# Scan inputs of the second mixer as 128-row products through a DRAM scratch, values as a feature tile, modulation sums by picked rows

### Which function is being tuned?

```python
def second_block(x, c, w_mod, b_mod, norm1_w, w_in, ...):
    c_act = jax.nn.silu(c)
    mod = (c_act @ w_mod[l] + b_mod[l])[:, None, :]          # 1024 x 6144 matrix, one row
    sh1, sc1, g1, sh2, sc2, g2 = jnp.split(mod, N_MOD, axis=-1)
    h = _rms(x, norm1_w[l]) * (1 + sc1) + sh1
    proj = h @ w_in[l]                                        # 1024 -> 512 + 512 + 128 + 128
    u, q, k, v = jnp.split(proj, [...], axis=-1)
    y_ssm = _s5(u, ...)                                       # 32 groups of 16 channels, 64 complex states
    y_attn = _swa_sink(q, k, v, rel_bias, sinks[l])           # window of 128, 8 query and 2 key heads
    mixed = jnp.concatenate([_rms(y_ssm, ...), _rms(y_attn, ...)], axis=-1)
    x = x + g1 * (mixed @ w_out[l])
    h2 = _rms(x, norm2_w[l]) * (1 + sc2) + sh2
    x = x + g2 * _conv_ffn(h2, ...)

def _s5(u, ...):          # s_t = a * s_(t-1) + B u_t  (complex, per group), y_t = Re(C s_t) + d * u_t
    ...                   # then z = gelu(y), z * sigmoid(z @ w_glu + b_glu)
```

### What was edited?

1. Modulation: the 48 one-column products become 16 products of 384 columns, whose weight operand holds one column of ones among zeros, so that each lands on a row of its own in one bank; three transposes bring the sums back. VectorE does seven steps in an up chunk and five in a down chunk instead of four and three, and all modulation is finished within the FFN.
2. The powers (18 operations), the lifted C (30) and the cosines and sines move into the FFN; GpSimd's operations for them move to VectorE.
3. The weight chunk that was rounded last before the boundary is rounded in two halves, one ahead of the norm's root and one behind the boundary. The explicit clearing of semaphores with its barrier goes; the barrier that ends a block stays.
4. Scan inputs: the powers are written to a DRAM scratch and read back with (step, channel) on the 128 partitions; the projected u is written and read back likewise, a write and four reads for each pair of tiles. One product of 128 rows then does what four of 32 rows did. u and the output bank are held step by step instead of chunk by chunk.
5. Values are a feature tile like the others (24 products of 512 columns), followed by four transposes. The lag weights are made right after the second projection chunk. The table of relative biases goes out from 128 partitions instead of 8.

```diff
-    EARLY = 6
-    AT_END = 10
-    UP, DOWN = 4, 3
-
-    def __init__(self, k, io, sb, ctx, pr, mods, keep_sem):
+    PLAN = (7,) * HALF + (5,) * KT + (0,) * 3 + (7,) * (HALF - 3) + (5,) * KT
+    GROUP = 4
+
+    def __init__(self, k, io, sb, ctx, pr, mods):
         self.k, self.w, self.mods, self.pr = k, io["w_mod"], mods, pr
         self.slots = sb("mod_w", [P, 2, KT // 2 * self.W], ctx=ctx)
         self.acc = sb("mod_acc", [P, self.KEPT, self.W], ctx=ctx)
         self.c = sb("mod_c", [P, KT], ctx=ctx)
-        self.ready, self.step, self.early = k.sem("mod_c_ready"), k.sem("mod_step"), k.sem("mod_early")
-        self.reduced = keep_sem("mod_reduced")
+        self.pick = sb("mod_pick", [P, 64], ctx=ctx)
...
+        self.summed_at = self.turn_of(8 * self.N) + 1
...
+    def set_picks(self, dve):
+
+        dve.memset(self.pick[:, :], 0.0).then_inc(self.picks, 1)
+        dve.wait_ge(self.picks, 1)
+        dve.memset(self.pick[:, 32:33], 1.0).then_inc(self.picks, 1)
...
-    def reduce(self, pe, c):
-        pe.wait_ge(self.step, 8 * (c + 1))
-        if c == self.EARLY:
-            pe.wait_ge(self.early, 1)
-        for t in range(3):
-            mm = pe.matmul(self.k.bank[7][:, 3 * c + t:3 * c + t + 1], self.acc[:, c % self.KEPT, P * t:P * t + P],
-                           self.k.ones[:, 0:1], start=True, stop=True)
+        self.at = upto
+
+    def reduce(self, pe, m):
+
+        pe.wait_ge(self.step, 8 * self.GROUP * (m + 1))
+        for q in range(self.GROUP):
+            mm = pe.matmul(self.k.bank[7][32 * q:32 * q + 32, 0:self.W], self.pick[:, 32 - m:64 - m],
+                           self.acc[:, (self.GROUP * m + q) % self.KEPT, :], start=(m == 0), stop=(m == 3))
         mm.then_inc(self.reduced, 1)
 
-    def reduce_after(self, pe, turn):
-
-        for c in range(self.AT_END):
-            if turn == (self.turn_of(8 * (c + 1)) + 2 if c < self.EARLY else HALF + KT + 3 + 2 * (c - self.EARLY)):
-                self.reduce(pe, c)
-
-    def finish_early(self, dve):
-        dve.wait_ge(self.reduced, self.EARLY)
-        dve.tensor_tensor(self.mods[:, 0:16], self.k.bank[7][:, 0:16], self.pr("b_mod")[:, 0:16], ALU.add)\
-            .then_inc(self.early, 1)
-
-    def finish(self, dve):
-        dve.wait_ge(self.reduced, self.N)
-        return dve.tensor_tensor(self.mods[:, 16:48], self.k.bank[7][:, 16:48], self.pr("b_mod")[:, 16:48], ALU.add)
+    def pe_after(self, pe, turn):
+
+        for m in range(4):
+            if turn == self.turn_of(8 * self.GROUP * (m + 1)) + 1:
+                if m == 0:
+                    pe.wait_ge(self.picks, 2)
+                self.reduce(pe, m)
+        if turn == self.summed_at + 1:
+            pe.wait_ge(self.copied, 1)
+            for t in range(3):
+                mm = pe.transpose(self.k.bank[7][:, P * t:P * t + P], self.acc[:, 0, P * t:P * t + P], self.k.ident)
+            mm.then_inc(self.turned, 1)
+
+    def dve_after(self, dve, chain, turn):
+
+        if turn == self.summed_at:
+            dve.wait_ge(self.reduced, 4)
+            dve.tensor_copy(self.acc[:, 0, :], self.k.bank[7][:, 0:self.W]).then_inc(self.copied, 1)
+        if turn == self.summed_at + 1:
+            dve.wait_ge(self.turned, 1)
+            chain.link(dve.tensor_tensor(
+                self.mods[:, :].rearrange("p (m q t) -> p m q t", m=4, q=4),
+                self.k.bank[7][:, 0:self.W].rearrange("p (t q r) -> p r q t", t=3, q=4)[:, 0:4, :, :],
+                self.pr("b_mod").rearrange("p (m q t) -> p m q t", m=4, q=4), ALU.add))
+            for n, norm in ((1, "norm1"), (4, "norm2")):
+                scale = self.mods[:, 8 * n:8 * n + 8]
+                ins = dve.scalar_tensor_tensor(out=scale, in0=scale, scalar=1.0, in1=self.pr(norm), op0=ALU.add,
+                                               op1=ALU.mult)
+            ins.then_inc(self.done, 1)
...
+        b_scratch = nc.dram_tensor("b_scratch", (2, P, 2 * TS, 2 * P), F, kind="Internal").ap()
+        u_scratch = nc.dram_tensor("u_scratch", (2, 2, P, S), F, kind="Internal").ap()
+        BESIDE_POWERS, BESIDE_LIFTS = (19, 20, 21), (26, 27, 28, 29)
+        POWERS, LIFTS = 6 * (TS - 1), 6 * (TS + 1)
...
+        def border_round(act, half, sem):
+
+            part = slice(CW // 2 * half, CW // 2 * half + CW // 2)
+            if half == 0:
+                act.wait_ge(k.w_loaded[(IN2 + 1) % 2], 16 * ((IN2 + 1) // 2 + 1))
+                act.wait_ge(k.w_used, IN2)
+            act.activation(k.whi[:, (IN2 + 1) % 2, part], k.raw[:, (IN2 + 1) % 2, part], ACT.Copy).then_inc(sem, 1)
+
+        def border_rest(dve, half, hi_sem, hi, lo_sem):
+
+            part = slice(CW // 2 * half, CW // 2 * half + CW // 2)
+            dve.wait_ge(hi_sem, hi)
+            dve.tensor_tensor(k.wlo[:, (IN2 + 1) % 2, part], k.raw[:, (IN2 + 1) % 2, part],
+                              k.whi[:, (IN2 + 1) % 2, part].bitcast(F), ALU.subtract).then_inc(lo_sem, 1)
...
-                for n in range(GU, IN2 + 4):
+                sp.dma_start(time[:, :], io["time"]).then_inc(time_in, 16)
+                for n in range(GU, IN2 + 3):
                     load_chunk(sp, k, n % 2, ffn.source(n) if n < IN2 else io["w_in2"][IN2_AT[n - IN2]], after_lo=n - 1)
                     for half in range(2, 2 * modulation.N):
-                        if modulation.turn_of(4 * (half - 1)) == n - GU - 4:
+                        if modulation.turn_of(4 * (half - 1)) == n - GU - 3:
                             modulation.load(sp, half)
+                    if GU + 24 <= n < GU + 32:
+                        pair, q = divmod(n - GU - 24, 4)
+                        sp.wait_ge(powered, POWERS)
+                        rows = slice(32 * q, 32 * q + 32)
+                        sp.dma_start(b_scratch[pair, rows, :, :],
+                                     powers[rows, :, :, 2 * pair:2 * pair + 2, :]
+                                     .rearrange("p m a b n -> p (m a) (b n)")).then_inc(b_out, 16)
+                    if n == GU + 24:
+                        sp.dma_start(ssm_c[:, :, :, :], io["ssm_c"].rearrange("p (a t n) -> p a t n", a=2, t=16))\
+                            .then_inc(c_in, 16)
...
-                pool.wait_ge(a_moved, 2)
-                pool.wait_ge(b_in, 16)
-                for n in range(1, TS):
-                    was, now = (powers[:, m, :, :, :].rearrange("p a t n -> p a (t n)") for m in (n - 1, n))
-                    for a, op in ((0, ALU.subtract), (1, ALU.add)):
-                        tt(twist[:, 0, :], was[:, 0, :], a_rows[:, a, :], ALU.mult)
-                        tt(twist[:, 1, :], was[:, 1, :], a_rows[:, 1 - a, :], ALU.mult)
-                        tt(now[:, a, :], twist[:, 0, :], twist[:, 1, :], op)
+                pool.sem_inc(cols_made, 1)
...
                     for j in range(KT):
+                        if half == 0 or j < KT - 1:
+                            ffn.act_weights(act, ffn.down_chunk(half, j) + 2)
                         if half == 1:
-                            if j == 0:
-                                act.preload_act_table_set("natural_log_exp_and_others")
                             act.wait_ge(ffn.added, KT + j + 1)
                             r3.act_square(act, k, x[:, j, :], j)
-                        if half == 0 or j < KT - 1:
-                            ffn.act_weights(act, ffn.down_chunk(half, j) + 2)
+                            if j == 0:
+                                act.wait_ge(time_in, 16)
+                                act.wait_ge(col_den, 2)
+                                turns(0)
+                                turns(1)
+                            if j in (1, 2):
+                                turns(j + 1)
+                            if 2 <= j < 6:
+                                sines(j - 2)
+                            if j == 5:
+                                act.preload_act_table_set("natural_log_exp_and_others")
+                border_round(act, 0, border_hi)
                 r3.act_root(act, KT, eps_col[:, 0:1])
-                act.preload_act_table_set("trig_and_small")
-                ffn.act_weights(act, ffn.down_chunk(1, KT - 1) + 2)
+                own.act = chain.n
...
+                def make_powers(e0, count):
+
+                    for e in range(e0, min(e0 + count, POWERS)):
+                        if e == 0:
+                            dve.wait_ge(a_moved, 2)
+                            dve.wait_ge(b_in, 16)
+                            dve.wait_ge(cols_made, 1)
+                        else:
+                            dve.wait_ge(powered, e)
+                        n, a, s = e // 6 + 1, e % 6 // 3, e % 3
+                        was, now = (powers[:, m, :, :, :].rearrange("p a t n -> p a (t n)") for m in (n - 1, n))
+                        if s == 0:
+                            ins = dve.tensor_tensor(twists[0], was[:, 0, :], a_rows[:, a, :], ALU.mult)
+                        elif s == 1:
```

(230 more changed lines are left out.)

238 lines of the change are left out of this document (116 added, 122 removed).

### What did one profiled run look like?

How to read it: one execution, slowest core, us unless ns; L and a number is a source line. 1 busy time by engine, 2 the same in 40 slices (tenths; PEclk the granted TensorE clock), 3 DMA queues, 4 the chain that set the end, 5 groups by cost and what they waited for, 6 DMA issues and landing times. The chain is left out here.

```text
span 1277.5 us, 15375 instructions
## 1 busy us (share of the span) xinstructions
PE 1227.9 (96%) x6230; PEld 965.1 (76%) x6230; DVE 762.7 (60%) x1224; ACT 485.4 (38%) x738; POOL 124.9 (10%) x124
## 2 busy tenths in 40 slices
PE   7999998899999999999997999879899999999998
PEld 5786665578888888888886795557688888888887
DVE  5536674755665865666555896846766652456542
ACT  5244545734322212222324814564434431333320
POOL 0000000014000800000010930014200000000000
PEclk9999999999999999999998998979899999999999
DMA  8311011222444355553443340102122223322222
GB/s 345 132 60 66 34 66 45 88 100 99 165 151 135 118 195 200 173 173 130 140 150 125 61 90 34 67 2 98 66 99 100 78 71 122 109 99 99 68 91 89
DMA packets 25829, 138.40 MB, mean 108 GB/s; under 512 B 2879, under 2 KB 5152, under 8 KB 16544
## 3 DMA queue, kind: packets, MB, share of 16 engines
q1 hardware_dynamic: 25760, 137.43, 31.8%
HBM read 133.75 MB, written 3.67 MB: 108 GB/s over the span
## 5 line engine op out<-in xcount | busy, mean ns | idle before, releaser
L133 PE MATMUL bank<-xhi_ffn,w_hi_part 128*128 128x512 f32 x704 | 278.1, 395 | 4.4 <-DVE xlo_ffn L233 4.4
L121 ACT ACTIVATE w_hi_part<-w_raw 128x2048 fp32r<-128x2048 f32 (+1 forms) x96 | 165.8, 1728 | 294.2 <-PE bank L135 292.4
L134 PE MATMUL bank<-xlo_ffn,w_hi_part 128*128 128x512 f32 x704 | 277.1, 394 | 0.0
L135 PE MATMUL bank<-xhi_ffn,w_lo_part 128*128 128x512 f32 x704 | 275.2, 391 | 0.0
L127 DVE TENSOR_TENSOR w_lo_part<-w_raw,w_hi_part 128x2048 fp32r<-128x2048 f32 (+1 forms) x96 | 199.0, 2073 | 111.1 <-ACT w_hi_part L121 107.3
L133 PEld LDWEIGHTS bank<-xhi_ffn,w_hi_part 128*128 128x128 f32 x704 | 133.0, 189 | 34.7 <-issue 5.4
L135 PEld LDWEIGHTS bank<-xhi_ffn,w_lo_part 128*128 128x128 f32 x704 | 132.9, 189 | 29.5
L134 PEld LDWEIGHTS bank<-xlo_ffn,w_hi_part 128*128 128x128 f32 x704 | 132.7, 188 | 27.8 <-issue 0.2
L361 DVE SCALAR_TENSOR_TENSOR squares<-bank,param,squares 128x511 f32<-128x511 f32 x88 | 63.9, 747 | 84.6 <-ACT squares L344 83.1
L133 PE MATMUL bank<-hhi_half,w_hi_part 128*128 128x512 f32 x240 | 94.2, 393 | 1.1 <-DVE w_lo_part L127 1.1
L133 PE MATMUL bank<-hhi,w_hi_part 128*128 128x512 f32 x240 | 94.6, 394 | 0.3 <-DVE w_lo_part L127 0.3
(11 more groups left out here) (363 smaller groups left out, 1927.8 us busy)
## 6 DMA issues: line engine op xcount, KB each, us to landing
mod_w<-in_w_mod SPq DMA_DIRECT2D x32, 768.0 KB, 4.4
w_raw<-in_w_gu SPq DMA_DIRECT2D x22, 1024.0 KB, 4.8
w_raw<-in_w_down SPq DMA_DIRECT2D x32, 704.0 KB, 4.1
w_raw<-in_w_up SPq DMA_DIRECT2D x22, 1024.0 KB, 4.8
w_raw<-in_w_in_f SPq DMA_DIRECT2D x8, 1024.0 KB, 4.9
w_raw<-in_w_out SPq DMA_DIRECT2D x8, 1024.0 KB, 4.8
w_raw<-in_w_in SPq DMA_DIRECT2D x5, 1024.0 KB, 4.7
x<-in_x SPq DMA_DIRECT2D x8, 256.0 KB, 6.8
```

The lines of the kernel that those rows point to most:

```text
L121: act.activation(k.whi[:, slot, 0:width], k.raw[:, slot, 0:width], ACT.Copy).then_inc(k.w_hi, 1)
L133: pe.matmul(out, whi, xhi, start=first, stop=False)
L134: pe.matmul(out, whi, xlo, start=False, stop=False)
L135: return pe.matmul(out, wlo, xhi, start=False, stop=last)
```

### What were the times without the change?

| what | value |
|---|---|
| time, median of 3 runs | 1279.91 us (1277.83 to 1280.53) |
| profiled execution, its own time | 1279.3 us |
| its span | 1277.5 us |
| granted clock, mean | 0.984 |
| PE busy | 1227.9 us (96%) |
| VectorE (DVE) busy | 762.7 us (60%) |
| ScalarE (ACT) busy | 485.4 us (38%) |
| GpSimd (POOL) busy | 124.9 us (10%) |

### What was predicted before the run?

TensorE was taken as full in three of the four places changed and idle at the boundary. Savings of 21.6 us less 2.5 us for transfers gave about 19 us less: 1261 us, range 1252 to 1270.

### Faster or slower?

Faster: a run takes 1.4% less time than it did.

The changed kernel takes 1260.82 us (median; 1256.7 to 1264.2), the kernel before 1278.87 us (four runs) on the same chip: a ratio of 0.9859, 95% interval 0.9824 to 0.9894, so 18 us less. The profiled execution of the changed kernel took 1264.2 us, with a span of 1262.3 us.

What follows compares the result with a forecast made beforehand.

Steps and rivals of the forecast that it cites:

- four gains: Four places, TensorE full in three and idle at the boundary: savings summing to 21.6 us before 2.5 us of uncovered transfers.
- Modulation sums: FFN stretch: 60 passes, 6.8 us, become 16 products of 384 columns, 3.4 us with transposes: 3.4 us less.
- Boundary: Between norm's root and scaling: chunk rounding moved ahead, angles made, one barrier left; scaling starts at 687.1, 5.5 us less.
- Scan inputs: Mixer: 128 products of 32 rows, 15.2 us, become 32 of 128 rows, 7.2 us: 8.0 us less.
- Values: Mixer: 96 products, 10.7 us, become 24 wide ones and four transposes, 6.0 us: 4.7 us less.
- The trip through DRAM: First scan inputs wait for a write and read behind 3 MB of other transfers: 2 to 3 us uncovered.
- The attention pairs keep their pace: Attention: no change in pace, since VectorE only loses one piece of rotation there.
- The strongest way to slower: FFN: VectorE stalls on modulation loads, falling 2 us behind in each of 19 up chunks, +38 us, 1299 us; slower 0.03.

### Why was the prediction right in its sum, and where its steps missed?

The prediction was 1261 us, 19 us less than before; measured were 1260.82 us and 18 us less (0.9859 of 1278.87). That the two meet this closely is luck: the steps missed by more than the sum did, and the four runs lie between 1256.7 and 1264.2 us. Behind the agreement stand four gains of about the right size, one of them for a wrong reason, and misses that partly cancel. By the traces the four gains sum to 23.7 us (21.6 foreseen), the transfers cost nothing (2.5 foreseen), and 8.7 us were given back ahead of, in and behind the attention (none foreseen): 15.0 us, as the two profiled executions differ by 15.2. The profiled execution of the changed kernel was the slowest of its four, 3.4 us over the median, so a part of the 8.7 us need not be there in the others.

**The main cause: TensorE has less to do where it is full, and its pause at the boundary is shorter.** Between the traces before and after, the stretch up to the FFN's last product became 4.0 us shorter, the boundary (from there to the first product of the second mixer's projection) 7.4, and the stretch from that product to the first scores 9.0; the attention became 4.4 us longer and what follows 1.0. Undoing parts bears this out: with the modulation, value and scan-input products in their old shapes (all 48 modulation products in the full stretch, u still in the new layout) the kernel took 1275.54 us, a ratio of 0.9979 (0.9961 to 0.9997) against 0.9859 (0.9824 to 0.9894): about 15 us of gain gone, though all that had moved between GpSimd, ScalarE and VectorE and the short boundary were still there. That it came so near the kernel before does not say that the boundary and the layout of u gave nothing: its trace keeps both (7.1 us, and 7.7 us of scan inputs), and against the kernel before it pays 4.0 us more up to the end of the FFN and 4.0 us more in the attention. The move of that work alone is thus not what gains most; it lets the boundary be short and the mixer run without waits until the last tile.

**Modulation sums (16 wide products and three transposes for 48 of one column), predicted 3.4 us, measured 4.0.** The FFN stretch went from 422.6 to 418.6 us. Of this, 1.1 us were two waits of TensorE for a weight rest in the trace of before that are absent after, so the products gave 2.9. With all 48 products in their old form within the FFN the stretch took 426.6 us, 8.0 more than the changed kernel.

**Boundary, predicted 5.5 us, measured 7.4.** The step was that rounding a weight chunk, a table load and one of two barriers leave the way between the norm's root and the scaling. The mechanism was right: with both halves of the chunk rounded behind the root and subtracted ahead of the barrier, and nothing else, the first projection product came 3.4 us later (10.5 us against 7.1) and the kernel took 1264.75 us. The mis-sized part is the barrier: I had kept its 2.15 us behind the root, and scaling started 0.31 us behind it (VectorE waited 0.67 us at the barrier, and 0.32 in the run with both halves behind the root). The explicit barrier with its clearing of semaphores was gone, which fits; no run put it back alone. The table load (1.28 us) had also gone from this chain, as foreseen.

**Scan inputs, predicted 8.0 us, measured 7.7 (15.2 to 7.5), for the wrong reason.** I took the gain for that of 128-row products over 32-row ones. With 32-row products on the new layout a group took 3.85 us, as against 3.73 with 128 rows and 7.59 in the kernel before, and the kernel took 1262.54 us. With the operand read at every fourth float again, a group took 7.52 us with 32 rows and 7.41 with 128, and the kernel took 1267.71 us. The granted clock was 1.00 over all these groups. The layout of u, step by step, halved the time; the rows hardly mattered, since four products on different groups of 32 rows ran side by side (128 instructions in 3.85 us where 128 rows have 32 in 3.73). The Trainium skill, SBUF — State Buffer, section "Door 1: The DMA port swizzle", says that memory lines are 16 bytes and that at least two accesses to a line are needed for full speed; a step of four floats gives one, and 7.5 us against 3.8 agree. The same passage also says "So how far you can stride for free depends on dtype: 4 fp32"; a step of four floats was not free here, and the measurement decides. The Trainium skill, TensorE: Matmul & The Clock Gate, section "Why this matters for your kernels", says that a product of 32 rows takes as long as one of 128 and that four on different rows run at once; 3.85 us against 3.73 for a group agree. So the trip through DRAM bought next to nothing on TensorE that the layout had not already given. A kernel with 32-row products straight from the projection, without the trip, was not tried: the rotated states lie over the powers that the second pair's products would still have to read.

**Values (24 wide products and four transposes for 96 narrow products), predicted 4.7 us, measured about 4.6.** The 96 products took 10.7 us in the kernel with the old shapes; the 24 wide ones start 0.23 us apart in the trace after and the transposes take 0.6 us, 6.1 together.

**The trip through DRAM, predicted 2 to 3 us uncovered, measured none.** The transfers for the first pair in the timeline after:

```profile
697.27 0.39 SPq L2085 DMA_DIRECT2D u_scratch<-proj  x1
...
700.05 1.80 SPq L2090 DMA_DIRECT2D b_powers<-u_scratch  x4
```

u goes out at 697.27, has landed when the four reads are issued from 700.05 to 701.85, and a read lands a median of 2.8 us after its issue, so by about 704.7. TensorE turns to the products at 706.48 with no pause. My mistake was to put the other transfers ahead of it: the reads of the powers were issued by 685.0 and landed within 8.8 us each.

**"The attention pairs keep their pace", wrong by 4.4 us in the profiled execution, and a wait of 3.0 us ahead of them.** I counted the rotation's piece that leaves the pairs (three operations that turn the scan's states back) as relief and did not look at where it went: in front of the attention, where VectorE's queue (scans, turning back, a weight rest, the heads' scaling) is the last thing that the first scores wait for. The lag weights (32 products that prepare the scan's output), which had given TensorE 2.0 us of work there, had been moved away too. TensorE was busy 1.03 us of 4 and then ran its first pairs at a granted clock of 0.50. With the lag weights moved back the kernel took 1256.69 us, a ratio of 0.9834 (0.9818 to 0.9850), the wait was still 2.6 us and the first pairs still ran at 0.50; with the three operations returned to the pairs as well the wait was gone, the first scores came 4.6 us sooner after the first projection product than in the changed kernel, and the time was 1254.21 us, a ratio of 0.9831 (0.9809 to 0.9852). The intervals of both overlap the changed kernel's (0.9824 to 0.9894); what tells them apart is the wait in the traces.

The 4.4 us inside the attention are not waiting: TensorE's waits there sum to 7.8 us, against 7.9 before. They go with the time at the lower clock in the first pairs, about 17 us against 7 by an estimate from windows of 4 us, and with a later drop. Nor are they there in every execution: in the kernel that read the scan inputs in strides, with the attention as changed and the same wait of 3.0 us ahead of it, the clock stayed at 1.00 until 772, 6.5 us past the first scores, and the attention took 59.3 us, 0.9 more than before. The Trainium skill, TensorE: Matmul & The Clock Gate, section "HAM oscillation — how this bites in real kernels", says that pauses of TensorE make its clock fall and what follows start slowly; the 0.50 behind the pause here agrees, and the kernel with the strided operand, at 1.00 behind a wait as long, shows that it need not come at once. Which drop is tied to which pause stays open: after windows with 1.54 and 1.55 us of work in 4, the clock fell in one kernel and stayed in the other.

**The strongest way to slower, VectorE falling behind by 2 us in each up chunk, did not come.** VectorE did wait for modulation's loads, 9.5 us in six places, but in no case long enough for TensorE to run dry: the waits of TensorE from 300 to 681 us sum to 0.6 us.

### What carries over to other kernels?

When a product is slow, change one property of it at a time before rebuilding the data's path: here the stride of the streamed operand was worth 7.5 us and the row count 0.2 us. Work moved from a busy stretch is only off the path if the place that it goes to is: look which engine's queue ends last in front of the next stage, and keep TensorE's filler there. A sum that comes out right is no proof of its terms: here 8.7 us were given back unforeseen, and larger gains, a hidden transfer and the spread of the runs covered it.

### What did the hardware show that I had not expected?

- A float32 product whose streamed operand has a step of 16 bytes takes twice as long, at 128 columns and a granted clock of 1.00: groups of 7.52 and 7.41 us against 3.85 and 3.73 with neighbouring elements.
- A strided output bank costs nothing at this size: the products from the states wrote every fourth float of the bank before and neighbouring ones after, 274 ns each in both.

```profile
L2324 PE MATMUL bank<-states,c_lifted 128*32 128x127 f32 x128 | 3.9, 274 | 0.0
```

```profile
L2451 PE MATMUL bank<-b_powers,c_lifted 128*32 128x127 f32 x256 | 7.8, 274 | 0.0
```

The rows are groups of one shape (before 128 of them in 3.9 us, after 256 in 7.8). The Trainium skill, SBUF — State Buffer, the same section, says that any non-contiguous access of PSUM significantly slows a product; this row does not agree, and the measurement decides.
- The granted clock differed between executions of one kernel: with the old shapes the ten runs had mean clocks of 0.977 to 0.987, and the run at 0.977 took 1278.85 us, those at 0.987 took 1268.63 and 1269.14 us.
